# Last expert's output kept on chip and summed to rows by one-hot products in a two-layer streaming encoder step

## The chip, the cores and the metric

The kernel runs on one core of one Trainium2 chip. The metric is the device time of one execution in microseconds (us). Before the change it is 1161.46 us, the median of three runs (1157.88 to 1167.65).

## What is computed

One inference step of a trunk of DEPTH = 2 layers over 576 rows (512 of a prompt, 64 of a sample) of width 1024. A layer is a mixer (sliding-window attention beside a gated MLP over chunks), a layer norm, a mixture of 16 experts of which each row takes two, and a second layer norm:

```python
def layer_tail(x, l, att_o, gm_o):
    mixed = concat([rms_norm(att_o, out_norm_a[l]), rms_norm(gm_o, out_norm_b[l])])
    x = layer_norm(ALPHA * x + mixed @ w_o[l], ln1_g[l], ln1_b[l])
    y = grouped_moe(x, w_router, router_bias, w_gate[l], w_up[l], w_down[l])
    return layer_norm(ALPHA * x + y, ln2_g[l], ln2_b[l])

def grouped_moe(...):        # per row: best group of 4 experts, then the top 2 inside it
    for e in range(16):
        h = silu(xt @ wg[e]) * (xt @ wu[e])
        y = y + combine[:, e:e + 1] * (h @ wd[e])
```

The first output of a row is that of its expert with the lower number, the second that of the other, so the last expert's output (number 15) is always a second output.

## The kernel before

The rows lie in five tiles of 128 (the last holds 64 rows of the sample), one per token group, in SBUF as `x`. Each engine has its own hand-written list of instructions, in a loop over the layers; engines meet only at counting semaphores, so the order of the lines in a list is the order of the work. PSUM is eight banks, A to H, of 128x512; a planner (`fill_plan`) only numbers the fills of each bank in the order in which TensorE makes them.

A layer goes in three stages. In the mixer TensorE makes four projections of each tile (`projection`, weights split into a high and a low half by ScalarE, `split_hi`, and VectorE, `split_lo`), scores, exponentials and values per tile, and the output product. ScalarE's list for tile t holds the copies of the turned probabilities (`probs_out`), the square root for the first layer norm of tile t - 3 (`root`, which waits for VectorE's variance) and the copies of the mixed rows. The mask of the scores is loaded by ScalarE's DMA queue in each layer, because its place is reused.

In the expert stage GpSimd gathers the rows of expert e from DRAM (`x1_rows`) by index, TensorE turns them and makes the gate, up and down products against weights that SyncE streams in, ScalarE copies the down banks C and D into `expert_out` (`expert_rows_out`), and GpSimd scatters that tile to DRAM (`y2_rows`, two rows of 4 KB for each token: the first and the second output), in `send`. Up to 128 rows of an expert are done this way; more would go through `overflow`, which this input doesn't enter.

The tail adds the two outputs to the rows and makes the second layer norm. SyncE loads `y_first`, all five tiles, once expert 14's scatter has landed (`out_free[0]`), and `y_second`, all five, once expert 15's has (`out_free[1]`); both lists stand in `load_outputs`. ScalarE scales the five tiles of `x` by ALPHA. VectorE then adds all five first outputs (`add_first`) and, tile by tile, the second output with its row sums (`add_second`), the centring (`centre_2`) and the scale and shift (`normalise`); ScalarE makes the square sums between them. In layer 0 TensorE follows with the next layer's first projection (`head`): it turns a normalised tile t (`turn_rows`), ScalarE and VectorE copy it out as high and low halves (`rows_hi_x`, `rows_lo_x`), and TensorE multiplies (`projection(l, 0, t)`). In `head` the turn of tile t + 1 stands before the projection of tile t from t = 1 on. Some products without use (`warm_products`) keep TensorE busy before it. In layer 1 the tiles go out to DRAM instead. The low halves of the next layer's first weights are made by VectorE at the same place: three units of four before the tail, one behind it.

## Time and profile before

| what | us |
|---|---|
| median of three runs | 1161.46 |
| the profiled execution | 1164.74 |
| its span, first to last instruction | 1163.1 |
| expert 15's last scatter to `y_second`'s first tile landed, layer 0 | 555.59 to 569.72 |
| the same in layer 1 | 1124.98 to 1138.31 |
| last VectorE instruction ends | 1159.81 |

Times in the rows count from the span's start. A row of the timeline reads: start, length, engine, line, operation, output and inputs, shape, count, and in brackets how long the engine sat idle before it and who ended that. A chain row has start, length and what the chain went through. TensorE's clock is given as a share of full speed.

### The profile page before, as it was taken

How to read it: one execution, taken by the hardware profiler on the slowest of the kernel's cores; microseconds unless marked ns; L12 is line 12 of the kernel's file. 1: busy time of each engine (PE TensorE's matmuls, PEld its weight loads, DVE VectorE, ACT ScalarE, POOL GpSimd, SP SyncE). 2: the span in 40 equal slices, each digit the busy share in tenths (PEclk: the TensorE clock that was granted, in tenths of full speed). 3: DMA queues.
4: the chain of work that ended last, by engine and by line, in shares of the span. 5: the costliest groups of instructions: out<-in, count | busy, mean ns of one | idle time of the engine just before them, and what ended most of it. 6: DMA issues, size and time to landing. Idle time of an engine off the chain costs nothing.

```text
span 1163.1 us, 16849 instructions
## 1 busy us (share of the span) xinstructions
PE 1043.3 (90%) x5403; PEld 875.7 (75%) x5403; DVE 894.6 (77%) x1148; ACT 718.1 (62%) x887; POOL 188.7 (16%) x162
## 2 busy tenths in 40 slices
PE   5999999969989999999389999998799999999950
PEld 4988888857878888887278878887677888888840
DVE  2696674579978999887757858646897888888956
ACT  2424765356868888877524266734576888787852
POOL 3000000016421101110020000000372311221100
PEclk9999889979989999999799999899899999999985
DMA  9423120339999999997734222020799999999934
GB/s 316 160 80 110 40 78 19 110 103 318 366 344 379 387 385 384 385 375 303 222 103 145 81 83 92 27 101 27 248 303 381 376 381 392 379 379 378 374 120 163
DMA packets 117061, 273.27 MB, mean 235 GB/s; under 512 B 10304, under 2 KB 13344, under 8 KB 116992
## 3 DMA queue, kind: packets, MB, share of 16 engines
q1 hardware_dynamic: 101232, 236.80, 56.6%
q0 software_dynamic: 14464, 33.01, 8.1%
q10 hardware_dynamic: 1296, 2.62, 0.6%
q8 instruction: 33, 0.54, 0.2%
q14 instruction: 36, 0.29, 0.1%
HBM read 262.02 MB, written 25.22 MB: 247 GB/s over the span
## 4 chain that ended last, share of the span: by engine, by line
PE 57%; DMA 17%; DVE 10%; issue 6%; ACT 4%; DVEq 3%; POOL 3%; SPq 0%; ACTq 0%; POOLq 0%
DMA raw_far<-in_w_gate 9%; PE bankA L2093 9%; PE bankA L1801 8%; PE bankB L2093 7%; PE bankB L1801 7%; PE bankC L2116 5%; PE bankD L2116 5%; PE bankC L1801 3%; POOL slot_rows L727 3%; PE bankD L1801 3%; PE bankG L1881 3%; DVE w_lo L453 2%; PE bankE L1789 2%; PE bankF L1789 2%; ACT w_hi L447 2%
## 5 line engine op out<-in xcount | busy, mean ns | idle before, releaser
L453 DVE TENSOR_TENSOR w_lo<-raw,w_hi 128x2048 fp32r<-128x2048 f32 (+1 forms) x152 | 340.7, 2261 | 57.1 <-ACT w_hi L447 54.1
L447 ACT ACTIVATE w_hi<-raw 128x2048 fp32r<-128x2048 f32 (+1 forms) x152 | 287.1, 1893 | 120.9 <-PE bankC L1801 40.9
L453 DVE TENSOR_TENSOR w_lo<-raw_far,w_hi 128x2048 fp32r<-128x2048 f32 x64 | 146.4, 2288 | 14.5 <-ACT w_hi L447 14.5
L447 ACT ACTIVATE w_hi<-raw_far 128x2048 fp32r<-128x2048 f32 x64 | 122.8, 1919 | 46.8 <-PE bankB L2093 22.6
L2093 PE MATMUL bankA<-w_hi,xe_hi 128*128 128x512 f32 x256 | 100.7, 394 | 3.4 <-DVE xe_lo L468 3.2
L2093 PE MATMUL bankB<-w_hi,xe_hi 128*128 128x512 f32 x256 | 102.8, 402 | 0.6 <-DVE w_lo L453 0.6
L2093 PE MATMUL bankB<-w_hi,xe_lo 128*128 128x512 f32 x256 | 100.1, 391 | 0.0
L2093 PE MATMUL bankA<-w_hi,xe_lo 128*128 128x512 f32 x256 | 99.9, 390 | 0.0
L2093 PE MATMUL bankB<-w_lo,xe_hi 128*128 128x512 f32 x256 | 99.8, 390 | 0.0
L2093 PE MATMUL bankA<-w_lo,xe_hi 128*128 128x512 f32 x256 | 99.8, 390 | 0.0
L707 POOL DMA_INDIRECT y_rows<-expert_out,idx x32 | 47.9, 1495 | 189.0 <-ACT expert_out L1005 181.3
L701 POOL DMA_INDIRECT rows<-x_rows,idx x24 | 34.6, 1443 | 224.2 <-PE bankF L1789 162.3
L2093 PEld LDWEIGHTS bankA<-w_hi,xe_hi 128*128 128x128 f32 x256 | 48.0, 188 | 16.8 <-DVE xe_lo L468 6.8
L2116 PE MATMUL bankC<-w_hi,h_hi 128*128 128x512 f32 x128 | 53.4, 417 | 4.8 <-DVE h_lo L468 4.8
L2093 PEld LDWEIGHTS bankB<-w_hi,xe_lo 128*128 128x128 f32 x256 | 48.0, 188 | 10.5
L2093 PEld LDWEIGHTS bankB<-w_hi,xe_hi 128*128 128x128 f32 x256 | 48.1, 188 | 10.1 <-DVE w_lo L453 1.1
L2093 PEld LDWEIGHTS bankA<-w_hi,xe_lo 128*128 128x128 f32 x256 | 48.1, 188 | 10.2
L2093 PEld LDWEIGHTS bankA<-w_lo,xe_hi 128*128 128x128 f32 x256 | 48.1, 188 | 9.6
L2093 PEld LDWEIGHTS bankB<-w_lo,xe_hi 128*128 128x128 f32 x256 | 48.2, 188 | 9.2
L2116 PE MATMUL bankC<-w_hi,h_lo 128*128 128x512 f32 x128 | 51.0, 398 | 0.0
L2116 PE MATMUL bankC<-w_lo,h_hi 128*128 128x512 f32 x128 | 50.9, 397 | 0.0
L2116 PE MATMUL bankD<-w_hi,h_hi 128*128 128x512 f32 x128 | 50.5, 395 | 0.0
(430 smaller groups left out, 2459.5 us busy)
## 6 DMA issues: line engine op xcount, KB each, us to landing
raw<-in_w_up SPq DMA_DIRECT2D x64, 1024.0 KB, 11.3
raw_far<-in_w_gate SPq DMA_DIRECT2D x60, 1024.0 KB, 12.3
raw<-in_w_down SPq DMA_DIRECT2D x60, 1024.0 KB, 12.3
raw<-in_w_in SPq DMA_DIRECT2D x12, 1024.0 KB, 8.8
raw<-in_w_o SPq DMA_DIRECT2D x8, 1024.0 KB, 5.5
x_rows<-x POOLq DMA_DIRECT2D x10, 512.0 KB, 3.0
raw<-in_w_gate SPq DMA_DIRECT2D x4, 1024.0 KB, 8.2
raw_far<-in_w_down SPq DMA_DIRECT2D x4, 1024.0 KB, 12.3
```

The source lines that it names most:

```text
L447: act.activation(w_hi[:, s % RB, :, 0:n], raw_unit(s)[:, :, 0:n], ACT.Copy).then_inc(hi_done, 1)
L453: dve.tensor_tensor(w_lo[:, s % RB, :, 0:n], raw_unit(s)[:, :, 0:n], w_hi[:, s % RB, :, 0:n].bitcast(F32), ALU.subtract).then_inc(lo_done, 1)
L701: pool.indirect_dma_start(out=rows[:, e % 2, :], out_offset=None, in_=x1_dram, in_offset=bass.IndirectOffsetOnAxis(ap=src.bitcast(U32), ax ...
L707: pool.indirect_dma_start(out=y2_dram, out_offset=bass.IndirectOffsetOnAxis(ap=idx[:, e, 0:1].bitcast(U32), axis=0), in_=expert_out[:, e % ...
L727: pool.indirect_dma_start(out=slot_dram, out_offset=bass.IndirectOffsetOnAxis(ap=slots[:, c:c + 1].bitcast(U32), axis=0), in_=ints[:, c, : ...
L1789: ins = pe.transpose(bank_of(name)[:, k * P:(k + 1) * P], src, ident)
L1801: ins = pe.matmul(out, a[:, k, 0:P], w[:, slot, j, 0:n], start=(m == b == 0), stop=(m == len(steps) - 1 and b == len(passes) - 1))
L1881: ins = pe.matmul(bank_of(("o", t))[:, h * 64:(h + 1) * 64], probs_t[:, j % 2, 2 * a + b, :], v[b], start=(b == (0 if t else 1)), stop=(b ...
L2093: ins = pe.matmul(out, a[:, 4 * k + t, (c % 2) * P:(c % 2 + 1) * P], w[:, (s + k) % RB, t, :], start=(k == t == 0 and a is xe_hi and w is ...
L2116: ins = pe.matmul(bank_of(f"down{h}")[:, :], a[:, 2 * j + r, cols], w[:, (s + j) % RB, 2 * r + h, :], start=(j == r == 0 and a is h_hi and ...
```

## The change

Expert 15's output is no longer scattered. ScalarE and VectorE copy banks C and D, as a high and a low half, into the place of the gathered rows (`last_hi`, `last_lo`: `xe_hi`, `xe_lo`), and TensorE multiplies them by a matrix of zeros and ones that GpSimd makes for each tile from the expert's row numbers (`places`, after expert 11's scatter), so that each row of the tile gets its output in a PSUM bank (`last_rows`). The other second outputs come from DRAM as before; a row whose second expert is 15 must read zeros there, so GpSimd fills all second rows with zeros in each layer (nine DRAM-to-DRAM transfers of 64 rows of 4 KB, behind the store of the sample's `gv` rows). For tiles 0 to 2, and for all tiles in the last layer, TensorE adds them to the bank by an identity product (`second_rows`); for tiles 3 and 4 of layer 0 VectorE adds them (`add_second`). VectorE then reads the two banks of a tile (`add_last`). SyncE loads first and second outputs tile by tile, all behind `out_free[0]` (`load_output`). In layer 0 `last_rows` of tiles 3 and 4 stands in `head`, behind the projections of tiles 0 and 1. The high and low halves of the next layer's weight units 2 and 3 are made later. And ScalarE's `root(0)` moves behind two more `probs_out`.

```diff
@@ SyncE
-                for j in range(2):
-                    sp.wait_ge(out_free[j], (NE // 2) * (l + 1) + 1)
-                    sp.sem_inc(held_sp, 1)
-                    load_outputs(j)
+                sp.wait_ge(out_free[1], (NE // 2) * (l + 1))
+                sp.sem_inc(held_sp, 1)
+                sp.wait_ge(out_free[0], (NE // 2) * (l + 1) + 1)
+                sp.sem_inc(held_sp, 1)
+                for t in range(NT):
+                    load_output(t, 0)
...
+                    load_output(t, 1)
@@ GpSimd
                 pool.dma_start(gmv_sample[l, 0], gv[0:DEC, 4, :]).then_inc(kv_out, 16)
+                hold(zero_out, 16)
+                for a in range(0, SEQ + DEC, DEC):
+                    pool.dma_start(y2_dram[2 * a:2 * a + 2 * DEC, :].rearrange("(p j) n -> p j n", j=2)[:, 1, :],
+                                   zero_dram[0].partition_broadcast(DEC)).then_inc(second_zero, 16)
...
+                pool.dma_start(iota_late[:, :], c_router[:, 2 * P:3 * P]).then_inc(iota_in, 16)
...
+                def places():
+                    hold(iota_in, 16 * l + 16)
+                    pool.tensor_copy(last_row, idx[:, NE - 1, 1:2]).then_inc(row_done, 1)
+                    hold(row_done, l + 1)
+                    for t in range(NT):
+                        ins = pool.tensor_scalar(place_of[t][:, :], iota_late[:, :], float(P * t), last_row, ALU.add, ALU.is_equal)
+                    ins.then_inc(places_done, 1)
...
-                    send(e)
+                    if e < NE - 1:
+                        send(e)
+                    else:
+                        pool.sem_inc(out_free[1], 1)
+                    if e == NE - 5:
+                        places()
@@ ScalarE
                     probs_out(t - 1, range(2))
-                    root(t - 3)
+                    if t > 3:
+                        root(t - 3)
                     probs_out(t - 1, range(2, 4))
+                    if t == 3:
+                        root(0)
...
-                    expert_rows_out(0, NE - 1)
-                    with act.If(l < DEPTH - 1):
-                        for s in range(2, RB):
-                            next_split(s)
+                    last_hi()
...
                 for t in range(NT):
                     act.activation(x[:, t, :], x[:, t, :], ACT.Copy, scale=ALPHA).then_inc(scaled, 1)
+                with act.If(l < DEPTH - 1):
+                    for s in range(2, RB):
+                        next_split(s)
@@ VectorE
+                def add_last(t):
+                    n = P if t < 4 else DEC
+                    dve.drain()
+                    for h in range(2):
+                        name = ("last", t, h)
+                        wait_filled(dve, name, l)
+                        part = x[0:n, t, h * HALF:(h + 1) * HALF]
+                        read(dve.scalar_tensor_tensor(out=part, in0=bank_of(name)[0:n, :], scalar=w12[0:n, t, 1:2], in1=part,
+                                                      op0=ALU.mult, op1=ALU.add, accum_out=sq[0:n, t, h:h + 1]), name)
+                    dve.drain()
+                    dve.tensor_scalar(mv[:, t, 0:1], sq[:, t, 0:1], sq[:, t, 1:2], -1.0 / D, ALU.add, ALU.mult).then_inc(mean_done, 1)
...
+                    def add_before(t):
                         add_first(t)
+                        if more and t >= SECOND_ON_PE:
+                            dve.drain()
+                            add_second(t)
...
-                    add_second(0)
+                    add_before(0)
+                    add_before(1)
+                    add_last(0)
                     for t in range(NT):
+                        if t + 2 < NT:
+                            add_before(t + 2)
                         if t + 1 < NT:
-                            add_second(t + 1)
+                            add_last(t + 1)
                         dve.wait_ge(square_done, NT * l + t + 1)
                         dve.sem_inc(held_dve, 1)
                         centre_2(t)
@@ TensorE
                     projection(l, 0, t)
+                    if between is not None and t + SECOND_ON_PE < NT:
+                        between(t + SECOND_ON_PE, True)
                     if t == 0:
                         turn_rows(l, 1)
...
+                wait_free(pe, ("last", 0, 0), l)
+                for _ in range(10):
+                    pe.matmul(bank_of(("last", 0, 0))[:, :], h_hi[:, 0, 0:P], h_hi[:, 0:2, :], start=True, stop=True)
+                pe.wait_ge(places_done, l + 1)
+                pe.sem_inc(held_pe, 1)
+                last_rows(0)
+                last_rows(1)
+                second_rows(0)
+                second_rows(1)
...
-                    warm_products(4)
-                    head(l + 1, True)
+                    warm_products(6)
+                    head(l + 1, last_rows)
```

The places where instructions move, as the two programs have them (lines of the kernel before are L1 to L2255, those of the changed one run some 10 to 120 higher).

TensorE, in `head`, before: the end of tile 1's projection (bank B) and the turn of tile 3 (`x` by `ident` into E and F), which waits for the normalised rows (`x_ready`).

```order
L1801 MATMUL bankB<-w_hi,x_turned 128x512
L1824 REGISTER_ALU
L373 REGISTER_ALU [waits x_ready]
L1789 MATMUL bankE<-ident,x 128x128 [waits freedE]
L1789 MATMUL bankE<-ident,x 128x128 x3
L1789 MATMUL bankF<-ident,x 128x128 [waits freedF]
L1789 MATMUL bankF<-ident,x 128x128 x3
```

The same place after the change; `place_of_123` is tile 4's matrix of zeros and ones.

```order
L1877 MATMUL bankB<-w_hi,x_turned 128x512
L387 REGISTER_ALU
L2270 MATMUL bankG<-xe_hi,place_of_123 64x512 [waits freedG,freedC]
L2270 MATMUL bankG<-xe_lo,place_of_123 64x512
L2270 MATMUL bankH<-xe_hi,place_of_123 64x512 [waits freedH,freedD]
L2270 MATMUL bankH<-xe_lo,place_of_123 64x512
L1900 REGISTER_ALU
L387 REGISTER_ALU [waits x_ready]
L1865 MATMUL bankE<-ident,x 128x128 [waits freedE]
L1865 MATMUL bankE<-ident,x 128x128 x3
L1865 MATMUL bankF<-ident,x 128x128 [waits freedF]
L1865 MATMUL bankF<-ident,x 128x128 x3
```

The four one-hot products of tile 4 now stand between tile 1's projection and tile 3's turn; those of tile 3 stand in the same way between tile 0's projection and tile 1's turn.

VectorE, in the tail of layer 0, before: tile 4's second add, tile 3's centring, tile 2's low halves (from E and F), tile 3's scale and shift.

```order
L1716 SCALAR_TENSOR_TENSOR x,small<-y_second,small,x 64x1024 [waits y_second_in4]
L1732 TENSOR_SCALAR small<-small 128x1
L1754 SCALAR_TENSOR_TENSOR x<-x,small,table 128x1024 [waits square_done]
L467 REGISTER_ALU
L468 TENSOR_TENSOR x_turned<-bankE,x_turned 128x512 [waits hi_x]
L467 REGISTER_ALU
L468 TENSOR_TENSOR x_turned<-bankF,x_turned 128x512 [waits hi_x]
L1323 RECIPROCAL small<-small 128x1 [waits sd2_done]
L1326 SCALAR_TENSOR_TENSOR x<-x,small,table 128x1024
```

The same place after the change: the add of tile 4 reads banks G and H, which the one-hot products shown above fill.

```order
L1802 SCALAR_TENSOR_TENSOR x,small<-bankG,small,x 64x512 [waits filledG]
L1802 SCALAR_TENSOR_TENSOR x,small<-bankH,small,x 64x512 [waits filledH]
L1805 TENSOR_SCALAR small<-small 128x1
L1826 SCALAR_TENSOR_TENSOR x<-x,small,table 128x1024 [waits square_done]
L481 REGISTER_ALU
L482 TENSOR_TENSOR x_turned<-bankE,x_turned 128x512 [waits hi_x]
L481 REGISTER_ALU
L482 TENSOR_TENSOR x_turned<-bankF,x_turned 128x512 [waits hi_x]
L1370 RECIPROCAL small<-small 128x1 [waits sd2_done]
L1373 SCALAR_TENSOR_TENSOR x<-x,small,table 128x1024
```

The order of the tiles is the same; what the add waits for has moved from a DMA to a TensorE product.

ScalarE, in the mixer, before: the copies of tile 2's probabilities with the square root for tile 0 between them.

```order
L869 ACTIVATE probs_t<-bankE 128x512 [waits filledE]
L869 ACTIVATE probs_t<-bankF 128x512 [waits filledF]
L910 ACT_TABLE_LOAD
L910 ACTIVATE small<-small 128x1 [waits var1_done]
L869 ACTIVATE probs_t<-bankE 128x512 [waits filledE]
L869 ACTIVATE probs_t<-bankF 128x512 [waits filledF]
```

After the change:

```order
L910 ACTIVATE probs_t<-bankE 128x512 [waits filledE]
L910 ACTIVATE probs_t<-bankF 128x512 [waits filledF]
L383 REGISTER_ALU
L910 ACTIVATE probs_t<-bankE 128x512 [waits filledE]
L910 ACTIVATE probs_t<-bankF 128x512 [waits filledF]
L951 ACT_TABLE_LOAD
L951 ACTIVATE small<-small 128x1 [waits var1_done]
```

The wait for VectorE's variance (`var1_done`) has moved behind the last two copies.

## Rows read from the trace of the kernel before

**Rows 1.** The page, part 4: shares of the chain that ended last

```profile
PE 57%; DMA 17%; DVE 10%; issue 6%; ACT 4%; DVEq 3%; POOL 3%; SPq 0%; ACTq 0%; POOLq 0%
```

**Rows 2.** The chain across the layer boundary (start us, us, what)

```profile
554.13 0.60 ACT expert_out L1005
...
555.59 9.39 DMA y_rows<-expert_out,idx
...
565.19 4.53 DMA y_second<-y_rows
...
579.77 5.75 PE bankA L1801 x24
```

**Rows 3.** The chain at the program's end

```profile
1123.53 0.60 ACT expert_out L1005
...
1124.98 8.58 DMA y_rows<-expert_out,idx
...
1158.53 1.28 DVE x L1326
```

**Rows 4.** SyncE's issues at the boundary, from the timeline

```profile
551.57 2.48 SPq L598 DMA_DIRECT2D y_first<-y_rows  x4
...
565.19 2.33 SPq L598 DMA_DIRECT2D y_second<-y_rows  x5
```

**Rows 5.** DMA issues: count, KB each, median us from issue to landing

```profile
mask<-in_c_mask ACTq DMA_DIRECT2D x2, 384.0 KB, 8.5
...
y_second<-y_rows SPq DMA_DIRECT2D x2, 256.0 KB, 9.0
```

**Rows 6.** VectorE in layer 0's tail, from the timeline

```profile
578.44 0.68 DVE L468 TENSOR_TENSOR x_turned<-bankE,x_turned 128x512 fp32r<-128x512 f32 x1
...
579.86 1.28 DVE L1326 SCALAR_TENSOR_TENSOR x<-x,small,table 128x1024 f32<-128x1024 f32 x1
581.06 1.28 DVE L1716 SCALAR_TENSOR_TENSOR x<-y_second,small,x 128x1024 f32<-128x1024 f32 x1
...
582.67 1.28 DVE L1754 SCALAR_TENSOR_TENSOR x<-x,small,table 128x1024 f32<-128x1024 f32 x1
```

**Rows 7.** TensorE: turns of tiles 2 and 3, and an fp32 product

```profile
589.47 0.65 PE L1789 MATMUL bankE<-ident,x 128*128 128x128 f32 x4 [3.08 <-DVE x L1326]
...
597.46 0.60 PE L1789 MATMUL bankE<-ident,x 128*128 128x128 f32 x4
...
693.56 1.02 PE L1909 MATMUL bankG<-gv,ws_t 128*128 128x512 f32 x2
```

**Rows 8.** Stretches: us, busy by engine, TensorE's clock, DMA share, GB/s

```profile
96.00:100.00 4.00, 4.00 (x21) 3.35 (x20) 1.62 (x3) 2.19 (x7) 0.00 (x0) 1.00 0.98 343
...
590.00:592.00 2.00, 2.00 (x10) 1.71 (x8) 1.83 (x4) 1.65 (x3) 0.00 (x0) 0.52 0.00 0
```

**Rows 9.** ScalarE, TensorE and VectorE around `root(0)`, from the timeline, both layers

```profile
159.17 0.29 ACT L910 ACTIVATE small<-small 128x1 f32<-128x1 f32 x1 [3.04 <-DVE small L1148]
...
160.00 3.67 PE L1881 MATMUL bankG<-kv,probs_t 128*128 128x64 f32 x16 [2.48 <-ACT probs_t L869]
...
160.87 1.28 DVE L1326 SCALAR_TENSOR_TENSOR x<-x,small,ln_shift 128x1024 f32<-128x1024 f32 x1
...
166.98 0.69 DVE L1260 SCALAR_TENSOR_TENSOR probs<-bankA,mask 128x512 f32<-128x512 f32 x1 [0.25 <-PE bankA L1899]
...
730.13 1.28 DVE L1326 SCALAR_TENSOR_TENSOR x<-x,small,ln_shift 128x1024 f32<-128x1024 f32 x1
...
735.59 0.69 DVE L1260 SCALAR_TENSOR_TENSOR probs<-bankA,mask 128x512 f32<-128x512 f32 x1 [0.26 <-PE bankA L1899]
```

**Rows 10.** The mask: chain in layer 1 (first row) and in layer 0

```profile
667.11 9.23 DMA mask<-in_c_mask
...
109.88 0.55 PE bankC L1899 x3
```

**Rows 11.** VectorE in layer 0, low half of tile 1's queries

```profile
108.28 0.69 DVE L468 TENSOR_TENSOR q_lo<-bankH,q_hi 128x512 fp32r<-128x512 f32 x1
```

More of the change, by code:

```diff
@@ L140, in fill_plan @@
         count[bank] += NE
+    for t in range(NT):
+        for h in range(2):
+            fill(("last", t, h), ("GH", "CD")[t % 2][h])
     return at, count
@@ L288, in build @@
         in_slot = over(base_m, "in_slot", [P, ON_CHIP, NT, P], BF16, at=QB + 4 * HALF)
+        place_of = [over(base_m, f"place_of{t}", [P, P], F32R, at=2 * QB + 8 * D + 512 * t) for t in range(NT - 1)]
+        place_of.append(nc.alloc_sbuf_tensor_at("place_of4", [P, P], F32R, offset=cache_at + 512))
+        iota_late = nc.alloc_sbuf_tensor_at("iota_late", [P, P], F32, offset=cache_at)
         slots = sb("slots", [P, 2 * NT], I32)
@@ L745, in send @@
                     scatter(e)
-                    hold(out_sent[e % 2], 16 * (l * (NE // 2) + e // 2 + 1))
+                    hold(out_sent[e % 2], 16 * (l * (NE // 2 - e % 2) + e // 2 + 1))
                     pool.sem_inc(out_free[e % 2], 1)
@@ L1060, in block_act, with last_hi @@
                     act.wait_ge(ov_sent, 16 * (ran + 1))
+                def last_hi():
+                    for h in range(2):
+                        hi_out(act, f"down{h}", l, t_cols(xe_hi, h, 1), hi_y, 0, NE - 1)
                 def next_split(s):
@@ L1071, in after_blocks @@
                     with act.If(l < DEPTH - 1):
-                        for s in range(RB):
+                        for s in range(2):
                             next_split(s)
@@ L1736, in normalise @@
                     spread(t, table[:, 2:4, :]).then_inc(x_ready, 1)
-                with dve.If(l < DEPTH - 1):
-                    for s in range(RB - 1):
-                        split_lo(dve, l + 1, s)
                 def tail(more):
@@ L1744, in tail @@
                     dve.sem_inc(held_dve, 1)
+                    dve.memset(sq[DEC:P, NT - 1, :], 0.0)
                     dve.drain()
-                    for t in range(NT):
+                    def add_before(t):
                         add_first(t)
-                    dve.memset(mv[DEC:P, NT - 1, 0:1], 0.0)
-                    dve.drain()
+                        if more and t >= SECOND_ON_PE:
+                            dve.drain()
+                            add_second(t)
                     def centre_2(t):
@@ L1769, in tail @@
                         rows_lo_x(l + 1, NT - 1)
-                        split_lo(dve, l + 1, RB - 1)
+                        for s in range(2, RB):
+                            split_lo(dve, l + 1, s)
                 with dve.If(l < DEPTH - 1):
@@ L1831, in warm_products, with head @@
                     pe.matmul(bank_of(("proj", 0, 0))[:, :], w_hi[:, 0, 0, 0:P], w_hi[:, 0, 0, :], start=True, stop=True)
-            def head(l, between=False):
+            def head(l, between=None):
                 turn_rows(l, 0)
@@ L1838, in head @@
                         turn_rows(l, t + 1)
-                    if t == 0 and between:
+                    if t == 0 and between is not None:
                         warm_products(5)
```

85 lines of the change are left out of this document (68 added, 17 removed).

## The prediction

> **What bounds the kernel now.** I read the page's shares of the chain first: TensorE 57%, DMA 17%, VectorE 10% [rows 1]. The reader is to see that the expert loops, which the change leaves alone, are most of it, so only four places can move. Then I read the chain at the two layer ends. In layer 0 ScalarE copies bank D at 554.13; a scatter of 9.39 us and a load of 4.53 us follow, and the next layer's first projection starts at 579.77 [rows 2]. At the program's end the same scatter takes 8.58 us, from 1124.98, and VectorE's last instruction ends at 1158.53 + 1.28 = 1159.81 [rows 3]. The tempting sum is that both scatters go, 9.39 + 8.58 = 18.0 us. It isn't mine, since what is late next has to be followed.
>
> **A. The layer boundary.** The loads now start with expert 14's scatter, where `y_first` started, at 551.57 [rows 4]. The price of a load: in the undisturbed `y_second` group the first tile lands 4.5 us after its issue [rows 2]; the last, issued at the group's end (some 567.0), lands 9.0 later, at 576.0 [rows 4, 5]. Between these two landings 3.5 half megabytes arrive in 6.4 us, 1.85 us each. Ten loads in turn then land at 556.1, 557.9, 559.8, 561.6, 563.5 (tile 2's first), 565.3, 567.2 and 569.0 (tile 3's second).
>
> VectorE's prices: a pass over 1024 columns is 1.2 us from start to start, a pass over a PSUM bank's 512 columns 0.6 (two of these and the 0.2 of a reciprocal fill 578.44 to 579.86), an add with row sums and mean 1.6 [rows 6]. So the new add from two banks is 2 x 0.6 + 0.4 and a 0.1 drain, 1.7. TensorE ends tile 0's products near 561.5: VectorE's low halves of D at about 557.5 (two weight splits stand before them), eight one-hot products at 0.24 (24 in 5.75 us, rows 2), and two identity products of at most 1.02 [rows 7]. The landing at 563.5 is later and sets the pace: tile 2's first add until 564.7, tile 1's new add 566.4, centring and scaling of tile 0 in 2.6, tile 3's two adds 2.5, tile 2's new add 1.7, centring 1.2, low halves of tile 0 1.2: 575.6 to 576.0, against 579.77. That is a gain of 3.8.
>
> It isn't kept. Tile 3's add waits for one-hot products queued behind tile 0's projection, tile 4's for those behind tile 1's, and behind each add in VectorE's list stands the scaling for which TensorE's next turn waits. From the last one-hot product to that turn: add 1.7, centring 1.2, low halves 1.2, reciprocal and scaling 1.5, hand-overs 0.2, in all 5.8, with TensorE idle. First round: projection 576.0 + 5.75, four one-hot products 1.0, then 5.8: tile 2 is turned at 588.5, against 589.47, where TensorE waited 3.08 already [rows 7]. Second round: before, 8.0 us lie between the turns of tiles 2 and 3 and the second one doesn't wait [rows 7]; now 8.0 + 1.0 + 5.8 gives 603.3 against 597.46: 5.8 late. After the 3.08 us of idleness the granted clock was 0.52, mostly its lower level of 1.2 GHz [rows 8], and the 8.0 us are 1.3 more than 5.75 and two turns of 0.45. A third such start costs 1.3 more. A = +7.1. Behind it nothing waits that could take this back: the rest of the head follows in TensorE's order. Bounds: +3 if loads land faster and no start is slow, +8.5 if the first projection starts slowly too.
>
> **B. The end.** Here all second adds are TensorE's. Bank D is copied by 1124.1 [rows 3]; low half, ten idle and eight one-hot products (4.3), two identity products (2.0) put tile 0's sums near 1131.8, its add ends near 1132.8, and the loads, paced as above, are ahead from there. VectorE then has three first adds (3.6), four new adds (6.8) and five times centring and scaling (2.63 each, 13.2): 1156.5 against 1159.81. B = -3.3. Bounds: 0, if TensorE runs at its lower level between its short bursts and each tile comes late; -5, if its idle products cost nothing.
>
> **C. `root(0)`.** ScalarE waited 3.04 us for the variance, until 159.17; only then could it copy the last probabilities, and TensorE began its 16 products at 160.00 after 2.48 idle [rows 9]. Now the copies go first and VectorE is late next: its scaling ends at 162.1, then it has some 0.5 of small work, 0.6 for the values and 1.2 for low halves before it reads the next scores, at 164.4 instead of 166.98. Layer 1: 730.13 + 1.2 + 2.3 = 733.6 instead of 735.59 [rows 9]. That is 2.6 + 2.0 = 4.6; I take off 1.0 for a TensorE that now waits some 3 us later on and may start slowly. C = -3.6, bounds -4.6 and 0.
>
> **D. The zero fill.** 576 rows of 4 KB are 2.36 MB; at the 343 GB/s that the DMA engines moved beside the mask load [rows 8] that is 6.9 us. GpSimd asks for them just before ScalarE asks for the mask, 384 KB [rows 5], which already takes 9.23 us, and in layer 1 the chain goes through it [rows 10]. The trace has no load beside such a fill, so: nothing at the lower end (a gain is excluded, work is only added), 6.9 a layer at the upper. I take 2.5: part of the fill has gone when the mask is asked for, and the mask was served in turn with 2 MB of weights, so it needn't wait for all that is queued. Layer 0 has a slack of 0.9, from the end of VectorE's low half at 108.97 to TensorE's next scores at 109.88 [rows 10, 11]. D = 1.6 + 2.5 = +4.1, bounds 0 and 12.9.
>
> Costed at nothing: GpSimd's six small operations after expert 11's scatter and the second index table's load, which lie in its waits for the next expert and for the indices; the two weight splits moved behind the tail, needed only by the second projection. If that cover went, 2.4 us for the splits.
>
> The sum is 7.1 - 3.3 - 3.6 + 4.1 = +4.3. On the profiled execution, 1164.74, that gives 1169.0. The median of the runs is 3.3 lower, so I predict 1161.46 + 4.3 = 1165.8.
>
> **The rivals.** First, slower by more than 1%: the mask lands only when the whole fill has. Then D is 6.0 + 6.9 = 12.9 and the sum +13.1: 1174.6. It passes 1% from a mask that is 6.2 us later. For it: the mask's 9.23 us are long for 384 KB, as if it ended with everything under way. Against it: the fill starts earlier. A rule of the Trainium skill speaks for it (DMA: Bandwidth & Descriptors, section Queues, rings and completion order): a completion's semaphore write lands only after every earlier write of that DMA engine, across its queues. By it a mask behind fill writes would count as landed after them, which is this rival's +13.1; no row here shows a fill.
>
> Second, the boundary keeps its gain: the adds of tiles 3 and 4 don't hold TensorE. Then A is -3.8, the sum -6.6, 1154.9. For it: before, tile 3's turn never waited. Against it: the order of the lists, in which add, scaling and turn stand in one row.
>
> Third, the full price of the scatters goes, as loads land much faster without them and VectorE isn't the next limit: -18.0 - 3.6 + 4.1, so 1144.0. Against it: 4.5 MB of loads and all five first adds now lie behind the point where only second adds lay.
>
> **How the numbers follow.** Forecast 0.58, first rival 0.15, second 0.20, third 0.07. One per cent, 11.6 us, is about what a measurement of this kernel tells from no change. Only the third rival is faster by more than that (0.07) and only the first slower (0.15); the forecast and the second stay within (0.78). For the range, the terms' bounds give -6.6 to +21.5 together; with the second rival inside and the first reached, 1154 to 1178 leaves some 2 in 10 out.
>
> **What would show it.** In the changed profile TensorE should sit idle some 5 us before the turns of tiles 2 and 3 in layer 0's end, released by VectorE's scaling, with VectorE waiting for banks C, D, G and H before it. The first projection should start some 4 us earlier after bank D's copy than now. The mask should take 11 to 13 us. The idle time of 2.48 before TensorE's 16 products should be gone, and from bank D's copy to the end of the program should be some 3 us less. I'm wrong if the turns don't wait, if the mask lands as before, or if loads in turn need much more or less than 1.85 us a half megabyte.

## The result, and the profile after

The changed kernel takes 1197.29 us, the median of four runs (1191.88 to 1198.15), against 1163.51 us for the kernel before in the same comparison (1157.88 to 1167.65). The ratio is 1.0289, 95% interval 1.0255 to 1.0323: slower by some 34 us. I had predicted 1165.8 us, between 1154 and 1178. The span of the profiled execution grew from 1163.1 to 1196.0 us.

The shares of the chain, against [rows 1]:

```profile
PE 53%; DMA 18%; DVE 12%; issue 6%; ACT 4%; DVEq 4%; POOL 3%; SPq 0%; ACTq 0%; POOLq 0%
```

TensorE lost four hundredths, though its products in the expert loops are the same; DMA and VectorE gained one and two. Shares don't tell where 33 us came from. What does is a list of the same events in both timelines, in order of time, and where their distance grows:

| event | before | after | later by |
|---|---|---|---|
| layer 0: TensorE's eight values products ahead of the place of `root(0)` | 156.08 | 161.70 | 5.6 |
| layer 0: VectorE adds bank B of tile 1's output product | 181.05 | 189.12 | 8.1 |
| layer 0: ScalarE copies bank D of the last expert | 554.13 | 562.30 | 8.2 |
| first projection of the next layer's head | 579.77 | 583.76 | 4.0 |
| turn of tile 2 | 589.47 | 598.00 | 8.5 |
| turn of tile 3 | 597.46 | 612.55 | 15.1 |
| second group of projections | 617.01 | 636.58 | 19.6 |
| layer 1: mask asked for | 667.11 | 689.22 | 22.1 |
| layer 1: first scores behind tile 0's output product | 719.13 | 749.96 | 30.8 |
| layer 1: VectorE adds bank B of tile 1's output product | 750.25 | 783.18 | 32.9 |
| layer 1: bank D of the last expert | 1123.53 | 1158.59 | 35.1 |
| VectorE's last instruction starts | 1158.53 | 1191.38 | 32.9 |

So in the prediction's terms: D, the fill, 5.6 + (30.8 - 22.1) = +14.3, predicted +4.1. C, `root(0)`, (8.1 - 5.6) + (32.9 - 30.8) = +4.6, predicted -3.6. A, the boundary, 22.1 - 8.2 = +13.9, predicted +7.1. B, the end, -2.2, predicted -3.3. And 2.2 us in layer 1's expert stage that no term had.

**The fill.** The chain of the kernel after in layer 0 and in layer 1 (start us, us, what):

```profile
95.29 15.31 DMA mask<-in_c_mask
...
116.97 1.00 PE bankC L1977 x3
...
689.22 15.74 DMA mask<-in_c_mask
```

The mask takes 15.31 and 15.74 us, where it took 9.23 in layer 1 [rows 10] and 8.5 in the median of the two [rows 5]. The row of the next scores holds three products in 1.00 us that took 0.55 [rows 10]: TensorE had waited 6.78 us for VectorE, and from 116 to 122 us its granted clock is 0.50. What the queues moved while the mask was on its way, in the kernel after from 104 to 106 us (queue, packets, MB, share of the 16 engines' time; q0 is GpSimd's, q1 SyncE's, q10 ScalarE's, on which only the mask is loaded), and in the last row the mask's queue from 108 to 110:

```profile
q0 software_dynamic: 95, 0.30, 48.1%
q1 hardware_dynamic: 94, 0.18, 31.5%
q10 hardware_dynamic: 94, 0.10, 14.5%
...
q10 hardware_dynamic: 45, 0.03, 8.1%
```

And in the kernel before, from 98 to 100 us:

```profile
q1 hardware_dynamic: 257, 0.49, 64.8%
q10 hardware_dynamic: 239, 0.24, 35.7%
```

Before, two queues were served with about as many packets each, 257 and 239. After, three were: 95, 94 and 94. That is a third of 283 packets in 2 us for the mask, where it had had half of 496. And the packets differ: 0.10 MB in 94 is 1 KB each for the mask, 0.30 MB in 95 is 3 KB on average for the fill. The mask is served in turn, as I had said, and just that makes it late.

**The square root.** TensorE in layer 0, from the values products on, and further down at the boundary:

```profile
162.99 1.96 PE L1959 MATMUL bankG<-kv,probs_t 128*128 128x64 f32 x16
...
171.27 0.74 PE L1877 MATMUL bankA<-w_hi,mt_hi 128*128 128x512 f32 x1 [2.76 <-DVE probs L1307]
...
583.76 0.79 PE L1877 MATMUL bankA<-w_hi,x_turned 128*128 128x512 f32 x1 [4.80 <-DVE x_turned L482]
...
598.00 1.11 PE L1865 MATMUL bankE<-ident,x 128*128 128x128 f32 x4 [4.86 <-DVE x L1373]
...
612.55 1.11 PE L1865 MATMUL bankE<-ident,x 128*128 128x128 f32 x4 [5.45 <-DVE x L1373]
...
636.58 0.58 PE L1877 MATMUL bankB<-w_hi,x_turned 128*128 128x256 f32 x1 [4.38 <-issue]
```

The 16 values products no longer wait, and take 1.96 us instead of 3.67 [rows 9]: so far the move is a gain, and a larger one than I had counted. But the first piece of tile 1's output product, at 171.27, now waits 2.76 us for VectorE to read bank A, which before it never did. Around that wait (stretch, us, busy by engine, then TensorE's clock, DMA share, GB/s):

```profile
164.00:168.00 4.00, 4.00 (x38) 3.65 (x38) 3.54 (x7) 3.94 (x7) 0.00 (x0) 1.00 0.00 0
168.00:172.00 4.00, 1.24 (x8) 0.95 (x6) 3.78 (x9) 3.99 (x14) 1.10 (x2) 0.92 0.50 172
172.00:176.00 4.00, 4.00 (x15) 3.51 (x14) 3.48 (x6) 3.86 (x11) 1.37 (x5) 0.50 0.05 20
176.00:180.00 4.00, 4.00 (x15) 3.43 (x14) 1.61 (x4) 3.98 (x12) 0.00 (x0) 0.50 0.00 0
```

TensorE is busy 1.24 of 4 us between 168 and 172, and from 172 to 180 its clock is 0.50, the 1.2 GHz level. Bank A's part of that product, 24 pieces with the router's rows between, takes 12.2 us (until bank B's first piece at 183.47) instead of 7.5. The kernel before, the first piece of bank A and the first of bank B:

```profile
167.95 0.50 PE L1801 MATMUL bankA<-w_hi,mt_hi 128*128 128x512 f32 x1
...
175.41 0.39 PE L1801 MATMUL bankB<-w_hi,mt_hi 128*128 128x512 f32 x1
```

**The boundary.** The turns of tiles 2 and 3 stand in the fence above, at 598.00 and 612.55, with 4.86 and 5.45 us of idleness, released by VectorE's scaling: the queueing that the prediction describes. VectorE waits for the products behind the projections:

```profile
591.84 0.75 DVE L1802 SCALAR_TENSOR_TENSOR x<-bankC,small,x 128x512 f32<-128x512 f32 x1 [4.07 <-PE bankC L2270]
...
606.68 0.74 DVE L1802 SCALAR_TENSOR_TENSOR x<-bankG,small,x 64x512 f32<-64x512 f32 x1 [8.81 <-PE bankG L2270]
...
1191.38 1.28 DVE L1373 SCALAR_TENSOR_TENSOR x<-x,small,table 128x1024 f32<-128x1024 f32 x1
```

The last row is the program's last VectorE instruction, in layer 1.

What I had not in the sum are the chain's pieces around these waits: tile 0's projection in 7.60 us where before it took 5.75 [rows 2], tile 3's in 7.41 where it took 5.49, a wait of 4.38 us ahead of the second group that was 1.59, and that group's first tile in 5.48 us where it took 3.13. The last row is in layer 1's tail.

```profile
583.76 7.60 PE bankA L1877 x24
...
614.52 7.41 PE bankC L1877 x24
...
636.58 5.48 PE bankB L1877 x24
...
1166.64 4.42 issue
```

The kernel before:

```profile
598.50 5.49 PE bankC L1801 x24
...
617.01 3.13 PE bankB L1801 x24
```

### The profile page after: what moved, and what is told of

Its sections match the earlier page's. It is cut to its first block, busy times and chain, and to the rows that moved or that the text cites. A ratio compares the mean times of both kernels' runs of the same rounds, so it can differ in the third digit from the quotient of the medians.

```text
span 1196.0 us, 17212 instructions
## 1 busy us (share of the span) xinstructions
PE 1082.7 (91%) x5487; PEld 901.4 (75%) x5487; DVE 903.1 (76%) x1174; ACT 719.5 (60%) x887; POOL 211.0 (18%) x193
## 4 chain that ended last, share of the span: by engine, by line
PE 53%; DMA 18%; DVE 12%; issue 6%; ACT 4%; DVEq 4%; POOL 3%; SPq 0%; ACTq 0%; POOLq 0%
DMA raw_far<-in_w_gate 10%; PE bankA L2171 8%; PE bankA L1877 8%; PE bankB L2171 6%; PE bankB L1877 6%; PE bankC L2194 4%; PE bankD L2194 4%; PE bankD L1877 3%; PE bankC L1877 3%; POOL slot_rows L752 3%; DMA mask<-in_c_mask 3%; ACT w_hi L461 2%; DVE w_lo L467 2%; PE bankG L1959 2%; PE bankE L1865 2%
## 5 line engine op out<-in xcount | busy, mean ns | idle before, releaser
L467 DVE TENSOR_TENSOR w_lo<-raw_far,w_hi 128x2048 fp32r<-128x2048 f32 x64 | 146.4, 2288 | 13.9 <-ACT w_hi L461 13.9
L732 POOL DMA_INDIRECT y_rows<-expert_out,idx x30 | 44.3, 1478 | 146.5 <-ACT expert_out L1049 143.6
L2171 PEld LDWEIGHTS bankB<-w_hi,xe_hi 128*128 128x128 f32 x256 | 48.1, 188 | 10.1 <-DVE w_lo L467 1.1
L2171 PEld LDWEIGHTS bankA<-w_hi,xe_lo 128*128 128x128 f32 x256 | 48.1, 188 | 10.1
L917 ACT ACTIVATE probs<-probs,small 128x256 f32<-128x256 f32 x80 | 39.5, 496 | 26.8 <-DVE small L1319 26.7
## 6 DMA issues: line engine op xcount, KB each, us to landing
raw<-in_w_gate SPq DMA_DIRECT2D x4, 1024.0 KB, 15.1
```

The source lines that it names most:

```text
L467: dve.tensor_tensor(w_lo[:, s % RB, :, 0:n], raw_unit(s)[:, :, 0:n], w_hi[:, s % RB, :, 0:n].bitcast(F32), ALU.subtract).then_inc(lo_done, 1)
L732: pool.indirect_dma_start(out=y2_dram, out_offset=bass.IndirectOffsetOnAxis(ap=idx[:, e, 0:1].bitcast(U32), axis=0), in_=expert_out[:, e % ...
L917: act.activation(probs[:, t % 2, h // 2, h % 2, :], probs[:, t % 2, h // 2, h % 2, :], ACT.Exp, bias=ntop[:, t % 2, h:h + 1], accum_out=de ...
L2171: ins = pe.matmul(out, a[:, 4 * k + t, (c % 2) * P:(c % 2 + 1) * P], w[:, (s + k) % RB, t, :], start=(k == t == 0 and a is xe_hi and w is ...
```

## Experiments

All are edits of the changed kernel, unless the kernel before is named. Microseconds from ratios are against 1163.5. In runs 1 to 5, 7 and 8 theory 1 is what the list above points to, and theory 2 mostly a term as I had predicted it.

**1. The fill later.** The nine transfers stand behind the load of the first layer norm's shift.

```diff
-                hold(zero_out, 16)
-                for a in range(0, SEQ + DEC, DEC):
...
                 pool.dma_start(ln1_shift, ln1_b[l].rearrange("(a c) -> a c", a=2).partition_broadcast(P)).then_inc(ln1_b_in, 16)
+                hold(zero_out, 16)
+                for a in range(0, SEQ + DEC, DEC):
```

> The changed kernel with one edit: GpSimd's zero fill is asked for later, behind the load of the first layer norm's shift, when the mask has long landed. Theory 1 (the mask lands only when the whole fill has; my account of the two traces puts 5.7 us in layer 0 and 8.7 in layer 1 on it): mask loads of 8 and 9 us again instead of 15.3 and 15.7, and 14.4 us less than the changed kernel, near 1183, ratio to the kernel before 1.016. Theory 2 (the fill was worth what I predicted, 4.1 us, and the mask is late for another reason): mask loads still near 15 us, or 4 us less at most, ratio 1.025. A price of the new place (the first weights of the experts, the stores of x) would show as less than 14.4.

Measured: 1184.33 us, ratio 1.0157 (1.0128 to 1.0186), so 15.4 us less than the changed kernel. The chain's mask rows in both layers:

```profile
95.81 8.13 DMA mask<-in_c_mask
...
684.55 8.99 DMA mask<-in_c_mask
```

Theory 1. The new place costs nothing that can be seen. TensorE's 2.75 us of waiting behind the moved square root is still there (at 162.36), so that wait is not the fill's.

**2. The square root back.**

```diff
-                    if t > 3:
-                        root(t - 3)
+                    root(t - 3)
                     probs_out(t - 1, range(2, 4))
-                    if t == 3:
-                        root(0)
```

> The changed kernel with ScalarE's square root for tile 0 back between the copies of the probabilities. Theory 1 (the move gains some 5 us at the scores, but TensorE then waits 2.75 us for VectorE, falls to its lower clock and makes the first output product of tile 1 in 12 us instead of 7.4: a net loss of 2.4 and 2.1 us): 4.5 us less than the changed kernel, ratio to before 1.025. Theory 2 (the move gains 3.6 as predicted, and the loss behind it has another cause, such as the late mask): 3.6 us more than the changed kernel, ratio 1.032.

Measured: 1191.35 us, ratio 1.0233 (1.0214 to 1.0252): 6.5 us less. TensorE waits ahead of the 16 values products again, as before the change, and no longer behind them. This time the products are not slow behind the wait: 2.00 us, where the kernel before had 3.67 behind 2.48 us of waiting [rows 9].

```profile
165.91 2.00 PE L1956 MATMUL bankG<-kv,probs_t 128*128 128x64 f32 x16 [2.69 <-ACT probs_t L910]
```

Theory 1: the move costs time.

**3. The one-hot products ahead of the projections.**

```diff
+                    if between is not None and t + SECOND_ON_PE < NT:
+                        between(t + SECOND_ON_PE, True)
                     wait_read(pe, ("xt", t, 1), l)
                     projection(l, 0, t)
-                    if between is not None and t + SECOND_ON_PE < NT:
-                        between(t + SECOND_ON_PE, True)
```

> The changed kernel with the one-hot products of tiles 3 and 4 ahead of the first projections of tiles 0 and 1 in the next layer's head, instead of behind them. Theory 1 (the turns of tiles 2 and 3 are late by 0.4 and 6.9 us because those products stand behind a projection, and a slow start follows each wait): TensorE's waits of 4.9 and 5.5 us before these turns fall to under 2 us, and the time to 8 us less than the changed kernel, ratio 1.022. Theory 2 (VectorE's list, not TensorE's queue, sets the turns): they stay above 4 us, and the time within 2 us of the changed kernel, ratio 1.027 to 1.029.

Measured: 1189.58 us, ratio 1.0216 (1.0195 to 1.0238): 8.5 us less. The turn of tile 3 doesn't wait any more; that of tile 2 waits as long as before the change [rows 7]. The wait ahead of the second group got longer:

```profile
599.89 0.90 PE L1865 MATMUL bankE<-ident,x 128*128 128x128 f32 x4 [3.08 <-DVE x L1373]
...
631.57 0.58 PE L1877 MATMUL bankB<-w_hi,x_turned 128*128 128x256 f32 x1 [5.45 <-issue]
```

Theory 1, but for the wait of tile 2, which I had expected under 2 us: there VectorE's list is the limit.

**4. The last layer's branch first.**

```diff
+                with pe.If(l > DEPTH - 2):
+                    for t in range(2, NT):
+                        last_rows(t)
+                        second_rows(t)
                 with pe.If(l < DEPTH - 1):
...
                     head(l + 1, last_rows)
-                with pe.If(l > DEPTH - 2):
-                    for t in range(2, NT):
-                        last_rows(t)
-                        second_rows(t)
```

> The changed kernel with the two last branches of TensorE's layer body exchanged: the one for the last layer (products of tiles 2 to 4) stands ahead of the one for the other layers (the next layer's head). Theory 1 (TensorE's idle 4.4 us before the second projection at layer 0's end, and the 4.4 us in the tail of layer 1, are the fetch of code behind a jump; now one jump less stands at each): the first falls to some 1.6 us, as before the change, with the slow start of 2.3 us behind it gone too, the second to under 1 us: 5 to 6 us less than the changed kernel, ratio 1.024. Theory 2 (the first wait comes from the late loads and splits of two weight units, 2 MB on their way just then): it stays near 4.4, only the tail gets some 1 us shorter, ratio 1.028.

Measured: 1196.34 us, ratio 1.0262 (1.0234 to 1.029): 3.1 us less, which the intervals don't part from no change. The wait in layer 1's tail, 4.42 us in the changed kernel and 4.1 to 4.5 in the other runs that keep the order, is gone; TensorE waits there for `y_second` instead, 3.8 us in three pieces. At layer 0's end 3.27 us of the 4.38 remain. So a jump over a branch costs TensorE some 4 us in the tail, but at layer 0's end one jump fewer takes away only a part of the wait.

**5. The weight splits in the tail.**

```diff
                             add_before(t + 2)
+                        if more and t == 2:
+                            for s in range(2, RB):
+                                split_lo(dve, l + 1, s)
...
-                        for s in range(2, RB):
-                            split_lo(dve, l + 1, s)
```

> The changed kernel with VectorE's low halves of weight units 2 and 3 not behind the tail but in it, behind the adds of tile 4, where VectorE waits 4 us. Theory 1 (TensorE's idle 4.4 us before the second projection at layer 0's end is its fetch of code behind the 2 MB of weights that SyncE can only ask for once these splits are done, at 625; in the runs so far TensorE goes on 1.3 to 3.6 us after those loads have landed): the loads are asked for some 30 us earlier, the idle time falls to about 1.6 us as before the change, and no slow start of 2.4 us follows it: 5 us less than the changed kernel, ratio 1.025. Theory 2 (the fetch takes this long by itself, as the changed code has one jump more): idle time still above 4 us, ratio 1.029 or above.

First the changed kernel's SyncE, where it asks for the last two weights of that stage:

```profile
625.05 1.51 SPq L525 DMA_DIRECT2D raw<-in_w_in  x2
```

Then the kernel before: its last one, and TensorE's second group:

```profile
607.11 0.37 SPq L511 DMA_DIRECT2D raw<-in_w_in  x1
...
617.01 0.38 PE L1801 MATMUL bankB<-w_hi,x_turned 128*128 128x256 f32 x1 [1.59 <-issue]
```

And this run:

```profile
584.05 13.85 SPq L525 DMA_DIRECT2D raw<-in_w_in  x4
...
639.89 0.38 PE L1878 MATMUL bankB<-w_hi,x_turned 128*128 128x256 f32 x1 [1.98 <-issue]
```

Measured: 1194.94 us, ratio 1.024 (1.0203 to 1.0277): 5.7 us less than the changed kernel by the medians of the ratios, but the intervals overlap. The rows are clear: with the loads asked for by 597.9 instead of 625.05, the wait is 1.98 us, and the first tile behind it takes 3.13 us again. Theory 1, though one reading in it is wrong: in the changed kernel and runs 1 to 4 TensorE doesn't go on 1.3 to 3.6 us after those loads have landed, but between 1.1 us before and 0.8 us after the second one lands (at 636.6 in the changed kernel, where TensorE goes on at 636.58).

The trace has a closer match, the packets of a queue that it marks as instruction. In the changed kernel from 632 to 634:

```profile
q8 instruction: 2, 0.03, 11.6%
```

These two packets of 16 KB start at 632.18 and 632.40, just when TensorE's last product ends (632.20), and the second is through at 634.84, 1.74 us before TensorE goes on. In all ten kernels of this document with such a wait at layer 0's end (all but runs 6, 9 and 10, where it is under 0.3 us) the last packet of q8 ends 1.6 to 1.9 us before TensorE goes on, and so it does in the tail of layer 1 in all six that have the wait there. It is two packets where the last layer's branch is jumped over as well, and one where it isn't (the kernel before, run 4 and runs 6 to 10). Where the weights had landed long before (runs 5, 6, 9 and 10), the first of them starts 2.6 to 2.9 us before TensorE's last product ends; where 2 MB are on their way (the changed kernel, runs 1 to 4 and 11), it starts at that end or up to 0.9 us later. So the fetch comes some 3 us later where weights are on their way.

That q8 is TensorE's queue for code is inferred from these times; the profile doesn't name its engine. The chain itself leads through VectorE's low half of a later unit (632.36 to 635.02), but that isn't what TensorE waits for: in the kernel before it goes on at 617.01, with this split under way from 615.59 to 617.88.

**6. All five together.**

> The changed kernel with all five edits of the runs before: the fill behind the load of the shift, the square root back in its place, the one-hot products of tiles 3 and 4 ahead of the projections, the last layer's branch ahead, the two weight splits in the tail. If the parts add up (0.0132, 0.0056, 0.0073, 0.0027 and an expected 0.004 less), ratio 0.996, near 1161; if what the scatter cost before (9.4 and 8.6 us on the chain) shows in full once nothing stands in its way, 0.985; if the parts overlap (the loop's end is waited for once, not twice), 1.000.

Measured: 1162.02 us, ratio 0.9974 (0.9946 to 1.0003). The five edits taken one by one give 39 us, together 36.6: within the intervals they add up, and nothing large is left unnamed. But the 9.4 and 8.6 us of the scatters don't show either.

**7 and 8. The kernel before with one part of the change.** Run 7 adds only the fill (its zeros are overwritten by the scatters); run 8 only moves the square root.

```diff
@@ 7
+                hold(zero_out, 16)
+                for a in range(0, SEQ + DEC, DEC):
+                    pool.dma_start(y2_dram[2 * a:2 * a + 2 * DEC, :].rearrange("(p j) n -> p j n", j=2)[:, 1, :],
+                                   zero_dram[0].partition_broadcast(DEC)).then_inc(second_zero, 16)
@@ 8
-                    root(t - 3)
+                    if t > 3:
+                        root(t - 3)
                     probs_out(t - 1, range(2, 4))
+                    if t == 3:
+                        root(0)
```

> The kernel before with the zero fill alone added, at the place where the changed kernel has it (its values are overwritten by the scatters, so it is work without use). Theory 1 (the mask waits for the whole fill and no other part of the change is needed for that): mask loads of 15 to 16 us, and 14.4 us more, ratio 1.012. Theory 2 (my predicted term): 4.1 us more, ratio 1.0035, mask loads of 10 to 11 us.

Measured: 1181.36 us, ratio 1.013 (1.0096 to 1.0164), 15.1 us more. The mask in the chain:

```profile
94.66 16.55 DMA mask<-in_c_mask
...
675.38 15.45 DMA mask<-in_c_mask
```

Theory 1, from the other side than run 1.

> The kernel before with the move of the square root for tile 0 alone. Theory 1 (each layer gains some 5 us at the scores and gives back 7.4 in the output product of tile 1, for which TensorE starts at its lower clock): 4.5 us more, ratio 1.004. Theory 2 (predicted term): 3.6 us less, ratio 0.997.

Measured: 1169.64 us, ratio 1.0034 (1.0008 to 1.006), 4.0 us more. TensorE in layer 0:

```profile
154.27 1.96 PE L1884 MATMUL bankG<-kv,probs_t 128*128 128x64 f32 x16
...
162.42 0.77 PE L1804 MATMUL bankA<-w_hi,mt_hi 128*128 128x512 f32 x1 [2.61 <-DVE probs L1263]
```

The values products start 5.7 us earlier than in the kernel before [rows 9], of which 3.1 stood there ahead of the moved place already; the first output piece starts 5.5 us earlier. And its clock:

```profile
160.00:164.00 4.00, 1.58 (x5) 1.33 (x5) 4.00 (x7) 3.99 (x17) 1.01 (x2) 0.76 0.56 191
164.00:168.00 4.00, 4.00 (x15) 3.52 (x14) 3.37 (x7) 3.85 (x10) 1.36 (x5) 0.50 0.00 0
```

Bank A's part then takes 13.6 us (until 176.01) instead of 7.5, and the lead of 5.5 us is a lag of 0.6, or of 3.7 without those 3.1. Theory 1: without a late mask the same thing happens.

**9. The splits behind the scaling of tile 2**, with the other four edits.

```diff
                         normalise(t)
+                        if more and t == 2:
+                            for s in range(2, RB):
+                                split_lo(dve, l + 1, s)
```

> The kernel with all five edits, but the two weight splits stand behind the scaling of tile 2 instead of ahead of the add of tile 3, where they held it for 2.2 us (TensorE still waits 4.1 us for the turn of tile 2 and starts slowly there). Theory 1 (VectorE's list up to the scaling of tile 2 sets the head): that wait falls to some 2 us, the time by 2 to 3.5 us, ratio to before 0.995. Theory 2 (the head is set further on, by ScalarE's copies of the first group or by TensorE's own work): no change, 0.9975.

Measured: 1161.6 us, ratio 0.9954 (0.9934 to 0.9973), faster than the kernel before by 0.3 to 0.7%. The turns of tiles 2 and 3:

```profile
592.45 0.65 PE L1862 MATMUL bankE<-ident,x 128*128 128x128 f32 x4 [3.08 <-DVE x L1369]
600.63 0.65 PE L1862 MATMUL bankE<-ident,x 128*128 128x128 f32 x4 [0.70 <-DVE x L1369]
```

The wait of 4.11 us for tile 2 is 3.08 again, and the slow start behind it is gone. In its chain TensorE's step to the second group, 1.59 us before the change, is now hardly there:

```profile
618.48 0.18 issue
618.66 3.13 PE bankB L1874 x24
```

Theory 1; against run 6 alone the gain is within the intervals. This profile also shows what the change itself is worth once nothing stands in its way: from bank D's copy to the next mask 108.85 us instead of 112.98 (559.91 to 668.76, and 554.13 to 667.11), from the last copy of bank D to VectorE's last instruction 31.94 instead of 35.00. That is 4.1 and 3.1 less, near the 3.8 that the prediction found for the boundary before it took it back, and its 3.3 for the end.

**10. Tile 0's add first**, on top of run 9.

```diff
-                    add_before(1)
                     add_last(0)
+                    add_before(1)
```

> The same as the kernel with the splits behind the scaling of tile 2, and VectorE adds tile 0's products ahead of tile 1's first output, for whose landing it waits (7.0 us from issue to landing, where I had taken 4.5 and 1.85 a load). Theory 1 (this landing starts the head and the last tail): 1 to 1.5 us less at each of the two layer ends, ratio 0.993. Theory 2 (TensorE's products of tile 0, behind those of tile 1, are as late as the landing): no change against the run with the splits there, 0.995.

Measured: 1162.12 us, ratio 0.9967 (0.9944 to 0.999): no gain. TensorE waits for tile 0's `y_second`, and VectorE for TensorE:

```profile
556.13 1.10 PE L2279 MATMUL bankG<-y_second,ident 128*128 128x512 f32 x2 [0.92 <-DMA y_second<-y_rows]
...
557.27 0.75 DVE L1798 SCALAR_TENSOR_TENSOR x<-bankG,small,x 128x512 f32<-128x512 f32 x1 [2.06 <-PE bankG L2279]
```

Theory 2, though by a transfer: the second output lands as late as the first of the next tile.

**11. The fill asked for behind the mask.**

```diff
                 act.dma_start(mask[:, :, :], c_mask.rearrange("c p n -> p c n")).then_inc(mask_in, 16)
+                act.sem_inc(mask_asked, 1)
@@ GpSimd
                 hold(zero_out, 16)
+                hold(mask_asked, l + 1)
```

> The changed kernel with the zero fill asked for right behind the mask instead of right ahead of it: GpSimd waits for ScalarE to have asked for the mask. Theory 1 (what is asked for first lands first; my prediction's part of the fill that has gone before, and its first rival, both go by what stands ahead): mask loads of 8 to 9 us, as without a fill, and some 14 us less than the changed kernel, ratio 1.016. Theory 2 (the DMA engines take packets of the three queues by turns, whichever was asked for first, and the mask's 384 KB go in packets of 1 KB beside packets of 4 KB of the others): mask loads of 13 to 16 us as before this edit, ratio 1.026 to 1.029.

Measured: 1184.68 us, ratio 1.0141 (1.0096 to 1.0186), 17.2 us less than the changed kernel; the mask takes 7.4 and 10.1 us. The queues from 98 to 100 us:

```profile
q1 hardware_dynamic: 241, 0.49, 65.6%
q10 hardware_dynamic: 211, 0.20, 29.4%
q0 software_dynamic: 14, 0.06, 7.2%
```

The expected number of theory 1, but the run doesn't part the two: the fill was asked for from 95.78 on and has moved 14 packets by 100, when the mask (184 packets from 96 to 98, 211 here, of some 400) is nearly through. In layer 0 there was nothing to take turns with. In layer 1 the fill came while the mask's last 140 packets were still to move (112, 151 and 132 packets of q0, q1 and q10 from 690 to 692), and the mask took 10.1 us, where it takes 9.0 to 9.8 in layer 1 of the kernels without a fill beside it. That a queue with nothing ready costs the others nothing is all that layer 0 shows; that turns are taken is shown by the counts in the changed kernel.

## Why the prediction was wrong

**D, mis-sized: the step that failed is "I take 2.5".** I had reasoned that part of the fill would be gone when the mask is asked for, and that the mask, served in turn with the weights, needn't wait for all that is queued. The first was of little use: GpSimd needs 4.47 us to ask for the nine transfers, until 96.55, and by 96 its queue had moved some 0.5 of the 2.36 MB. The second had the mechanism and drew the wrong end from it: a load with small packets that takes turns gets a third of 283 packets in 2 us instead of half of 496, and lands with the last of the fill (the slowest of the nine took 14.4 us, the mask 15.3). Added to the mask were 6.5 us in layer 1 (15.74 - 9.23), near the 6.9 of a whole fill, which the first rival had. That rival's D, 12.9, is 1.4 short of the 14.3 found. Behind the mask TensorE's clock adds some 2 us in each layer, as its next scores start slowly; layer 0 got 4 us back, by luck: a slow stretch that the kernel before had there (16 values products of tile 1 in 3.52 us, now 1.96) fell away, as it did in run 8, which has no fill. Runs 1, 7 and 11 put 15 to 17 us on the fill. And 45 of the mask's own packets still move from 108 to 110 us, so it was the data that came late, not the word of it. The Trainium skill (DMA: Bandwidth & Descriptors, section Queues, rings and completion order) says that each DMA engine goes round the queues that have work, one packet at a time; the counts of 95, 94 and 94 agree; whether the page's packet is what the profile counts as one, no run here shows. The rule of the same section that I had named for the rival, that a completion's write lands only after every earlier write of that engine, would have given the same time, and no run here needs it.

**C, wrong in sign: "I take off 1.0 for a TensorE that now waits some 3 us later on and may start slowly".** The wait was foreseen and measured, 2.76 us. Ahead of it the gain was 5.2 us (5.6 late at 161.70, 0.4 late at the scores, 165.75 against 165.31), more than my 2.6, as the values products also ran at full clock. But the price behind it is 7.6 us in layer 0 (from 0.4 to 8.1 late): the wait itself, and a product of 7.5 us that takes 12.2. Before, the idleness lay ahead of 16 narrow products of 3.67 us, where the slow start cost 1.7; the move carried it to the longest product around. Run 8 shows it by itself.

**A, right up to the turn of tile 3, then short by half.** First projection: 3.8 us earlier predicted, 8.2 - 4.0 = 4.2 measured. Turn of tile 3: 5.8 late predicted, 15.1 - 8.2 = 6.9 measured. Both are near in part by luck. The loads landed somewhat earlier than by my 4.5 and 1.85 us (tile 1's first output 7.3 us after the first issue, where I had 8.2), and from there on VectorE's own list sets the start, not tile 2's landing as I had it; and the first projection starts slowly, behind 4.80 us of idleness, which I had only in the upper bound. Then two steps failed. "Behind it nothing waits that could take this back" is nearly true (1.2 us came back), but the turn and the projection of tile 3 start slowly, +1.0 and +1.9. And "the two weight splits moved behind the tail, needed only by the second projection", costed at nothing with 2.4 if the cover goes, cost 5.1: not by the splits, but by what SyncE does when they are done. It asks for 2 MB at 625.05, and the fetch of TensorE's next code, which lies behind a jump, runs into them: 2.8 us more of waiting, and 2.35 for a slow start. Runs 3 and 5 take back 8.5 and 5.7, together 14.2 of 13.9, though run 5's part is within the intervals. Runs 4 and 5 show that one jump fewer and earlier loads each shorten the wait, and the packets in run 5's section that it ends with the fetch.

**B, right**: -2.2 of -3.3. The 4.42 us in the tail are behind another jump, but VectorE had work for all but 1.1 us of them; in run 6, without that wait, it is -2.4 (1123.70 to 1156.30).

**Outside the terms**: in layer 1's expert stage one gather of rows took 9.54 us beside the weights, where it took 7.05; this was not tried by itself. Kernel after, then before:

```profile
919.61 9.54 DMA rows<-x_rows,idx
```

```profile
885.62 7.05 DMA rows<-x_rows,idx
```

Three of the four terms fell beyond their own bounds. Slow starts have a part in each: they were counted as 1.0 or 1.3 us, from places where the kernel before shows them, and cost up to 4.7 here. In D the mask's turns are the larger part, and in A the wait for code, 2.8 us, is as large as the slow start behind it. The rival with D = 12.9 was the near one; the second rival's gain at the boundary shows only in run 9, and the third's full price of the scatters nowhere. (The terms' upper bounds add up to 21.4, not 21.5; nothing hangs on it.)

## What to carry to other kernels

Count packets, not bytes, when a load is to share the DMA engines with a new transfer: a small one with 1 KB packets lands with the big one beside it, and asking for the big one only once the small one is asked for (or has landed) costs one line. A wait taken away ahead of short work and paid back ahead of a long product can lose more than it gains; look for what TensorE does first behind each wait. And when work is moved off the path, follow the buffer that it frees: the load which that starts may run into something that never showed in the list, here the fetch of another engine's code.

## What was not expected of the hardware

TensorE's price for 2.5 to 2.8 us of idleness depends on what stands behind it, and isn't always paid: 16 products of 64 columns took 3.67 us behind 2.48 of waiting in the kernel before and 2.00 behind 2.69 in run 2, where the granted clock stayed at 1.00; without a wait they take 1.96. Bank A's 24 pieces of 512 columns took 12.2 us instead of 7.5, and 13.6 in run 8. And a jump in TensorE's list, over a branch or back to the loop's start, costs between 0.2 us (runs 6 and 9) and 5.45 (run 3): 0.2 to 0.3 with one packet of code and the weights landed (runs 6, 9 and 10), 1.98 with two (run 5), 1.59 to 2.31 with one and 1 MB on its way (the kernel before, runs 7 and 8), 3.27 with one and 2 MB of weights on their way (run 4), 4.38 to 5.45 with two and these (the changed kernel, runs 1 to 3 and 11).
